# Two units projected together tile by tile, and beta carried in the exponents of a gated DeltaNet kernel

**Profile.** How to read it: one execution, slowest core, us unless ns; L and a number is a source line. 1 busy time by engine, 2 the same in 40 slices (tenths; PEclk the granted TensorE clock), 3 DMA queues, 4 the chain that set the end, 5 groups by cost and what they waited for, 6 DMA issues and landing times.

```text
span 1172.3 us, 15998 instructions; the slowest of 8 cores (1156.2 to 1172.3 us)
## 1 busy us (share of the span) xinstructions
PE 954.2 (81%) x6278; PEld 879.3 (75%) x6278; DVE 704.4 (60%) x1257; ACT 398.1 (34%) x710; POOL 221.5 (19%) x156
## 2 busy tenths in 40 slices
PE   1836999999567778846897778988878999959998
PEld 0214888888567767746887678988867999959998
DVE  4676899999344578994769887765523331063320
ACT  1247256776154444314333233422121111021110
POOL 0260101101044454203213222334100000000000
PEclk9965999999778888977998888989888999979999
DMA  9902647765667767886734543858189873949924
GB/s 279 320 3 54 215 126 246 227 220 209 162 178 205 222 159 244 243 257 166 190 87 116 183 117 119 242 160 293 55 279 360 270 243 98 345 168 289 296 82 161
DMA packets 143986, 231.15 MB, mean 197 GB/s; under 512 B 51567, under 2 KB 99815, under 8 KB 141863
## 3 DMA queue, kind: packets, MB, share of 16 engines
q1 hardware_dynamic: 141607, 221.74, 61.0%
q10 hardware_dynamic: 2304, 8.39, 2.4%
HBM read 204.70 MB, written 25.39 MB: 196 GB/s over the span
## 4 chain that ended last, share of the span: by engine, by line
PE 50%; DVE 17%; issue 12%; DMA 12%; POOL 4%; ACT 3%; SPq 2%; POOLq 0%; DVEq 0%; ACTq 0%; PEldq 0%
PE ps L500 11%; PE ps L1156 7%; PE ps L1143 7%; PE ps L1147 7%; DMA wgu<-w_units_in 3%; PE ps L932 3%; DMA xs<-xT 2%; PE ps L961 2%; PE ps L946 2%; PE ps L939 2%; DMA astg<-ada_t_in 2%; PE ps L918 2%; PE ps L510 2%; DMA astc<-ada_t_in 1%; DMA decay<-gc_scratch 1%
## 5 line engine op out<-in xcount | busy, mean ns | idle before, releaser
L500 PE MATMUL ps<-pxh,wh 128*128 128x446 f32 (+1 forms) x408 | 161.6, 396 | 30.3 <-DVE pxl L1488 30.3
L500 PE MATMUL ps<-pxl,wh 128*128 128x446 f32 (+1 forms) x408 | 152.3, 373 | 0.0
L500 PE MATMUL ps<-pxh,wl 128*128 128x446 f32 (+1 forms) x408 | 152.1, 373 | 0.0
L586 DVE SCALAR_TENSOR_TENSOR acc<-pad,small,acc 128x1332 f32<-128x1332 f32 x64 | 126.8, 1981 | 1.5
L500 PEld LDWEIGHTS ps<-pxh,wh 128*128 128x128 f32 x408 | 79.7, 195 | 43.2 <-issue 23.9
L1143 PE MATMUL ps<-wide,wgu 128*128 128x148 f32 (+1 forms) x704 | 94.9, 290 | 10.4 <-DVE wide L1127 9.9
L1143 PEld LDWEIGHTS ps<-wide,wgu 128*128 128x128 f32 x704 | 90.3, 197 | 11.1 <-DVE wide L1127 10.3
L1147 PE MATMUL ps<-wide,wgu 128*128 128x148 f32 (+1 forms) x704 | 91.4, 283 | 0.0
L381 POOL TENSOR_TENSOR wl<-wraw,wh 128x1024 fp32r<-128x1024 f32 x17 | 44.8, 2636 | 243.7 <-ACT wh L377 233.7
L1147 PEld LDWEIGHTS ps<-wide,wgu 128*128 128x128 f32 x704 | 87.7, 193 | 0.0
L500 PEld LDWEIGHTS ps<-pxl,wh 128*128 128x128 f32 x408 | 79.8, 196 | 8.4 <-issue 2.7
(11 more groups left out here) (247 smaller groups left out, 1756.3 us busy)
## 6 DMA issues: line engine op xcount, KB each, us to landing
wgu<-w_units_in SPq DMA_DIRECT2D x49, 1024.0 KB, 6.3
astg<-ada_t_in SPq DMA_DIRECT2D x53, 512.0 KB, 6.4
wdn<-w_down_in SPq DMA_DIRECT2D x16, 1408.0 KB, 11.8
k<-k_scratch SPq DMA_DIRECT2D x30, 512.0 KB, 5.8
astc<-ada_t_in SPq DMA_DIRECT2D x27, 512.0 KB, 8.0
wraw<-w_units_in SPq DMA_DIRECT2D x17, 512.0 KB, 8.0
wqb<-w_units_in ACTq DMA_DIRECT2D x16, 512.0 KB, 11.1
decay<-gc_scratch SPq DMA_DIRECT2D x15, 512.0 KB, 7.8
```

The costliest lines, as they stand in the source:

```text
L500: mm = pe.matmul(out, wt[v % 2][:, k * P:(k + 1) * P], x, start=k == 0 and n == 0, stop=k == KT - 1 and n == 2)
L586: ins = dve.scalar_tensor_tensor(a[:, :], p_[:, j:j + CV], conv_tap(kv, h, j), a[:, :], ALU.mult, ALU.add)
```

**Timings so far.**

| what | value |
|---|---|
| time, median of 2 runs | 1178.15 us (1174.69 to 1181.6) |
| profiled execution, its own time | 1174.1 us |
| its span, slowest of 8 cores | 1172.3 us (cores 1156.2 to 1172.3) |
| TensorE matmul busy | 954.2 us (81%) |
| VectorE busy | 704.4 us (60%) |
| ScalarE busy | 398.1 us (34%) |
| GpSimd busy | 221.5 us (19%) |
| 0 to 60 us: TensorE busy, DMA share | 30.3 us, 0.89 to 1.00 |
| 60 to 120 us: TensorE busy, granted clock | 29.7 us, 0.73 / 0.50 / 0.66 by 20 us |
| 500 to 540 us: TensorE busy | 16.5 us |
| chain of 15 chunks | about 538 to 840 us |

**Reference program.**

```
hin = rms_norm(h, norm_mix_w) * (1.0 + sc1) + sh1      # sh1, sc1: silu(cond) @ ada_w + ada_b
qkv = silu(dw_conv(p[..., :3 * DN_DIM], conv_w))       # p = hin @ w_in
beta = sigmoid(gates[:2]);  g = -exp(a_log) * softplus(gates[2:] + dt_bias)
...
gc = cumsum(g)                                         # in a chunk
decay_mat = where(lower, exp(gc_i - gc_j), 0)
t_mat = where(strict, beta * (k k^T) * decay_mat, 0) + eye
...
def step(S, xs):
    v_new = u_c - w_c @ S
    o = q_c @ S + qk_c @ v_new
    S = S * exp(gl_c) + k_c^T @ v_new
```

**Patch.** The head of the kernel: x is loaded first and turned first, the first modulation shifts are computed between the turns, and the scales are computed on TensorE with the weights as the stationary operand (no copy and turn afterwards). `mods_done` is signalled by halves. VectorE alone scales the tiles by the norm and cuts the low parts of the first two weight units. Units 0 and 1 are projected together, tile by tile, into six banks.

The chunks: log(beta) (with a very large negative number for tokens outside) is added to the exponents. So the decay's exponent has the bias lbeta - gc, `kdec` takes lbeta as well, `nt` is one product of two tiles, and VN is only negated, by ScalarE. The mask lets the diagonal in, so the copy of the decay with the identity added (`decay_incl`, GpSimd) goes, and the decay tile itself is stored. The state scaled by the chunk's decay (SG) moves from GpSimd to ScalarE. The inversion steps and late products are spread in another way over the chain.

```diff
-    m[K_SF], m[K_SB] = np.where(c > r, 0, FAR), np.where(c < r, 0, FAR)
+    m[K_SF], m[K_SB] = np.where(c >= r, 0, FAR), np.where(c <= r, 0, FAR)
...
-            steps(dve.tensor_scalar(y[:, :, 16:32], out[:, :, 16:32], 0.0, None, ALU.mult))
-            assert steps.n == G_LOG, steps.n
-            dve.wait_ge(g_act, 3)
...
+            dve.tensor_scalar(off, off, -1.0, -FAR, ALU.add, ALU.mult)
+            steps(dve.tensor_tensor(cols["lbeta"][:, :], cols["lbeta"][:, :], gt_[:, :], ALU.add))
+            steps(dve.tensor_tensor(cu(cols["lbeta"]), cu(cols["lbeta"]), off.rearrange("p (n x) -> p n x", x=1).to_broadcast([P, NU, HEADS]), ALU.add))
...
+            steps(dve.tensor_tensor(cols["kdec"][:, :], cols["etot"][:, :], cols["gc"][:, :], ALU.subtract))
+            dve.tensor_tensor(cols["bias"][:, :], cols["lbeta"][:, :], cols["gc"][:, :], ALU.subtract)
+            steps(dve.tensor_tensor(cols["kdec"][:, :], cols["kdec"][:, :], cols["lbeta"][:, :], ALU.add))
...
+        def proj_first_pe(pe):
+            pe.wait_ge(w_lo, 2)
+            for k in range(KT):
+                pe.wait_ge(n_lo, k + 1)
+                for v in range(2):
+                    for i, (o, w) in enumerate(PIECES):
+                        for n, (wt, lo) in enumerate(((wh, 0), (wh, 1), (wl, 0))):
+                            x = (pxlv if lo else pxhv)[:, k, o:o + w]
+                            mm = pe.matmul(bank(3 * v + i, w), wt[v][:, k * P:(k + 1) * P], x, start=k == 0 and n == 0, stop=k == KT - 1 and n == 2)
+                        if k == KT - 1:
+                            mm.then_inc(p_made, 1)
...
-                sp.wait_ge(s_["g_incl"], wins_before(u) + 1)
-                sp.dma_start(gid[wins_before(u)], gincl[:, :]).then_inc(gi_stored, 16)
+                sp.wait_ge(s_["g_exp"], u + 1)
+                sp.dma_start(gid[wins_before(u)], G[u % NG][:, :]).then_inc(gi_stored, 16)
...
-            for h in range(HEADS):
-                if h % 4 == 0:
-                    dve.wait_ge(s_["kk_made"], 2 * u + h // 4 + 1)
-                ins = dve.scalar_tensor_tensor(nt[u % 2][:, hs(h)], ps[:, 6 * HALF + h * P:6 * HALF + (h + 1) * P], colu("beta", u, h), G[u % NG][:, hs(h)], ALU.mult, ALU.mult)
+            for g in range(2):
+                dve.wait_ge(s_["kk_made"], 2 * u + g + 1)
+                ins = dve.tensor_tensor(nt[u % 2][:, gs(g)], bank(6 + g), G[u % NG][:, gs(g)], ALU.mult)
...
-            wait_state(pool, n)
-            need(pool, s_["s_made"], 2 * nst(n))
-            pool.tensor_tensor(v8(SG), v8(state_in(u)), colu("etot", u, 0, 8).rearrange("p (h x) -> p h x", x=1).to_broadcast([P, HEADS, P]),
-                               ALU.mult).then_inc(s_["sg_made"], 1)
...
+            if u not in LAST_U:
+                wait_state(act, n)
+                need(act, s_["s_made"], 2 * nst(n))
+                for h in range(HEADS):
+                    ins = act.activation(SG[:, hs(h)], state_in(u)[:, hs(h)], ACT.Copy, scale=colu("etot", u, h))
+                ins.then_inc(s_["sg_made"], 1)
...
+            for g in range(2):
+                act.wait_ge(s_["vn_made"], 2 * n + g + 1)
+                need(act, s_["su_made"], 2 * nst(n))
+                need(act, s_["o_made"], 2 * nwin(n))
+                act.activation(VN[:, gs(g)], bank(g), ACT.Copy, scale=-1.0).then_inc(s_["vn_read"], 1)
...
-            for g in range(2):
-                dve.wait_ge(s_["vn_made"], 2 * n + g + 1)
-                dve.tensor_tensor(v4(VN, g), b4(g), col4("nbeta", u, g), ALU.mult).then_inc(s_["vn_read"], 1)
...
-        LATE_N = [0, 0, 0, 0, 0, 2, 2, 2, 2, 2, 3, 3, 3, 4, 4]
+        LATE_N = [0, 2, 2, 2, 0, 1, 1, 1, 1, 3, 3, 3, 3, 3, 2]
...
-            for k in range(1, KT, 2):
-                pool.tensor_tensor(xsv[:, k, :], xsv[:, k, :], nrs[:, :], ALU.mult).then_inc(n_tp, 1)
...
+            for ks in ((0, 1), (2, 3), (4, 5, 6, 7)):
+                for k in ks:
+                    turn(k)
+                dve.wait_ge(ada_silu, 3)
+                for k in ks:
+                    shift(k)
...
-                inv_run(dve, ichain, min(o + (0, 2, 3, 4)[place], o1), min(o + (2, 3, 4, 8)[place], o1))
+                inv_run(dve, ichain, min(o + (0, 4, 8, 8)[place], o1), min(o + (4, 8, 8, 8)[place], o1))
                 for b in range(late_n(n), late_n(n + 1)):
-                    if (0, 0, 1, 3)[b - late_n(n)] == place:
+                    if (0, 1, 2)[b - late_n(n)] == place:
```

More of the change, by code:

```diff
@@ L209, in build @@
         const = put("const", N_CONST * P)
-        cols = {k: put("col_" + k, NU * HEADS) for k in ("beta", "nbeta", "gc", "kdec", "etot")}
+        cols = {k: put("col_" + k, NU * HEADS) for k in ("lbeta", "bias", "gc", "kdec", "etot")}
         srow = put("srow", D)
@@ L231, in build @@
         junk = sb("junk", D, grow_at)
-        srowc, mrow = sb("srowc", D, low + 16 * KB), sb("mrow", D, low + 20 * KB, parts=2)
-        adas = [sb(f"adas{i}", 4 * D, px_at + 16 * KB * i) for i in range(2)]
-        adac = [sb(f"adac{i}", 4 * D, px_at + 16 * KB * (2 + i)) for i in range(2)]
+        half_at = px_at + 4 * KT * TC
+        srowc = sb("srowc", D, half_at + 2 * KT * TC + 16 * KB)
+        adas = [sb(f"adas{i}", 2 * D, a + 8 * KB * o) for i, (a, o) in enumerate([(at, o) for at in (px_at, half_at) for o in range(2)])]
+        adac = [sb(f"adac{i}", 2 * D, a + 8 * KB * o) for i, (a, o) in enumerate([(at + 2 * KT * TC, o) for at in (px_at, half_at) for o in range(2)])]
+        assert 16 * KB <= 2 * KT * TC and 20 * KB <= 2 * KT * TC
         xsv = xs[:, :].rearrange("p (k t) -> p k t", k=KT)
@@ L340, in meet @@
             eng.wait_ge(phase_end, 4 * n)
-        start_loaded, x_loaded, ada_loaded = sem("start_loaded"), [sem(f"x_loaded{i}") for i in range(KT // 2)], [sem(f"ada_loaded{i}") for i in range(2)]
-        adac_loaded = [sem(f"adac_loaded{i}") for i in range(2)]
-        n_tp, x_copied, x_turned = (sem(x) for x in ("n_scaled_pool", "x_copied", "x_turned"))
+        small_loaded, const_loaded, rows_loaded = sem("small_loaded"), sem("const_loaded"), sem("rows_loaded")
+        x_loaded, ada_loaded, adac_loaded = ([sem(f"{n}{i}") for i in range(m)] for n, m in (("x_loaded", KT // 2), ("ada_loaded", 3), ("adac_loaded", 2)))
+        x_copied, x_turned = sem("x_copied"), sem("x_turned")
         n_sq, n_sum, n_rs, ln_read, n_t, n_y, n_m, n_hi, n_lo, n_win = (sem("n_" + x) for x in (
             "squares", "summed", "rstd", "sums_read", "scaled", "modulated", "masked", "hi", "cut", "window"))
-        ada_silu, ada_made, ada_copied, ada_turned, mods_self, mods_done = (sem(x) for x in (
-            "ada_silu", "ada_made", "ada_copied", "ada_turned", "mods_self", "mods_done"))
+        ada_silu, ada_made, mods_self, mods_done = (sem(x) for x in ("ada_silu", "ada_made", "mods_self", "mods_done"))
         w_loaded = [sem(f"w_loaded{i}") for i in range(2)]
@@ L454, in gates_dve @@
             steps(dve.tensor_scalar(y[:, :, 0:16], out[:, :, 0:16], -1.0, None, ALU.mult))
[L455 to L457 removed]
             sel = lambda d: sc(C_SEL + NU * d, NU).rearrange("p (n x) -> p n x", x=1).to_broadcast([P, NU, HEADS])
             cu = lambda t: t[:, :].rearrange("p (n h) -> p n h", n=NU)
[L460 to L461 removed]
+            off = ga[4][:, 0:NU]
+            dve.tensor_tensor(off, sc(C_SEL, NU), sc(C_SEL + NU, NU), ALU.add)
+            dve.tensor_tensor(cu(cols["lbeta"]), y[:, :, 0:8], sel(0), ALU.mult)
+            dve.tensor_tensor(cu(gt_), y[:, :, 8:16], sel(1), ALU.mult)
             dve.tensor_tensor(cu(gu_), s2[:, :, 16:24], sel(0), ALU.mult)
             steps(dve.tensor_tensor(cu(gb_), s2[:, :, 24:32], sel(1), ALU.mult))
[L464 to L465 removed]
+            dve.tensor_scalar(off, off, -1.0, -FAR, ALU.add, ALU.mult)
+            steps(dve.tensor_tensor(cols["lbeta"][:, :], cols["lbeta"][:, :], gt_[:, :], ALU.add))
+            assert steps.n == G_GU, steps.n
+            steps(dve.tensor_tensor(cu(cols["lbeta"]), cu(cols["lbeta"]), off.rearrange("p (n x) -> p n x", x=1).to_broadcast([P, NU, HEADS]), ALU.add))
         def gates_summed(dve):
@@ L473, in gates_summed @@
             steps(dve.tensor_copy(cols["gc"][:, :], ps[:, 7 * HALF:7 * HALF + nh]))
-            dve.tensor_tensor(cols["kdec"][:, :], cols["etot"][:, :], cols["gc"][:, :], ALU.subtract).then_inc(g_dve, 1)
-            steps.n += 1
             assert steps.n == G_GC, steps.n
+            steps(dve.tensor_tensor(cols["kdec"][:, :], cols["etot"][:, :], cols["gc"][:, :], ALU.subtract))
+            dve.tensor_tensor(cols["bias"][:, :], cols["lbeta"][:, :], cols["gc"][:, :], ALU.subtract)
+            steps(dve.tensor_tensor(cols["kdec"][:, :], cols["kdec"][:, :], cols["lbeta"][:, :], ALU.add))
+            assert steps.n == G_BIAS, steps.n
         kind = lambda v: "" if v < 0 else "g" if v == 0 else "k" if v <= HEADS else "v" if v < W_CUT else ""
@@ L491, in proj_pe @@
                     prep_pe(pe, ev(v, i - 1))
-                if v < W_CUT:
```

(129 more changed lines are left out.)

52 lines of the change are left out of this document (16 added, 36 removed).

**Estimate beforehand.** The prediction took TensorE's wait for normalised input and the state chain's steps to set the time; 15 + 6 + 33 + 4 = 58 us, of which 53 were kept, gave 1125 us (1098 to 1152).

**After the run.** Run time went down by 4.8%.

The kernel after takes 1120.26 us (median of 11 runs), the kernel before 1174.57 us (median of 10 runs beside it). The ratio is 0.9521, 95% interval 0.949 to 0.9551: about 54 us faster. In some executions of either kernel the cores of one die were granted a lower clock and the time was some per cent longer: ratios here compare the executions without it, the medians in us take in all, and rows are read on cores without it. The table puts milestones of the same core (core 0) side by side; both profiled executions had it at or within half a microsecond of the longest span.

What follows compares the result with a forecast made beforehand.

Steps and rivals of the forecast that it cites:

- the head: Start of the kernel, up to the gate sums: reordered loads and two units per tile were to give about 15 us.
- the preparation of the chunks: Stretch before the state chain: dropping the gi copy ends a 9.88 us wait on its store, counted as 6 us.
- The chain: State chain: scaling on ScalarE and inversion steps after Y, 3 us in 11 steps, 33 us; 4 us in four last.
- a risk: State chain: VN held behind other copies on in-order ScalarE, part of some 4 us lost in each of 15 steps.
- Late weights: Last four chain steps: they still wait for late weights; spreading the late products was to give 4 us.
- The other half of the argument: After the last tile: 96 matmuls, 19 us, move ahead, but little lands; gate sums await late weights and VectorE's chain.
- The 5 us kept back for the clock: Whole kernel: terms sum to 58 us, 53 kept, since a busier TensorE may be granted less clock.
- The way to slower, Z held behind SG: State chain: ScalarE, in order, holds Z behind the scaled state over 2.34 us; about 1190 us, slower at 0.04.

**Why the prediction came out, and where its terms were off.**

The prediction said 1125 us (1098 to 1152) and it measured 1120.26 us, so the direction and the sum held, in part by luck: the head gave less than its term and the preparation of the chunks more. The main cause of the outcome, as measured: the chain of 15 chunks, from its first to its last VN, fell from 292.0 to 252.6 us on core 0, 39.4 of the 58.4 us between the two profiled spans of that core. TensorE's waits ahead of the Y product fell from 33.1 to 6.6 us there, and with the waits went the low clock behind them. Three edits make this together: the new spread of VectorE's fill work, and the copies SG (the scaled state) and VN on ScalarE. With the old spread put back alone, the chain took 21.5 us more by the median over the cores and the kernel 1139.83 us; with SG back on GpSimd alone, 20.1 us more and 1130.34 us; with VN back on VectorE alone, 15.6 us more and 1134.27 us. The new spread alone in the kernel before took its time to 0.9899. That the three leave nothing of the 39 us over is not shown, as a kernel with all three undone was not run.

- **The chain, forecast 33 + 4 us.** The size was nearly right (39.4 us), but made up in another way. The forecast said 3 us in each of 11 steps. Measured, the four steps 5 to 8 gained 6.9 us each on core 0 (94.7 to 67.1 us), and the first three 2.8 us each, or 2.1 us by the medians. The 3 us left out that TensorE, after such a wait, also runs the next products slower: the Y product took 3.78 us behind a 4.19 us gap and 2.05 us behind a 0.99 us gap. The granted clock was 0.59 over the 5 us behind the gap and 1.00 where the gap was short. The Trainium skill's page "TensorE: Matmul & The Clock Gate", Part 1, says the array's clock is halved after idle time and released by activity. Behind the gaps of the chain the trace agrees; in the head it does not, as the clock stayed at 0.50 while TensorE was busy for 20.00 of 20.00 us with the scales' products.
- **What SG on ScalarE saves in a step.** SF fell from 3.05 to 1.40 us, as the forecast took it, but SI, for which it had no term, rose from 1.42 to 3.52 us in the middle steps. SI and SF together take 4.92 us, where they took 4.47 us. What brought Y forward is that the inversion steps no longer stand ahead of it (some 2.5 us a step before), and SG on ScalarE keeps SF from being slow as well: with SG back on GpSimd the two took 6.57 us and steps 5 to 8 together 11.1 us more.
- **VN on ScalarE had no term at all**; it stood only as a risk. It is what keeps the new spread from costing time where VN stands behind the fill: with VN on VectorE the first three steps took 64.0 instead of 50.0 us by the medians over the cores.
- **Late weights, forecast 4 us gained in the last four steps.** Little or nothing came: by the medians over the cores they took 78.0 us before and 76.3 us after, and on core 0 they lost 3.5 us (78.3 to 81.8 us). There VectorE waited 8.95 us for one load and then ran two late products of 3.31 and 3.38 us, where such a product takes 1.22 us in other steps, with the new state's sum behind them. GpSimd's products `ke` and `blk` ran beside the two.
- **The head, forecast 15 us, measured 8.6 us at the gate sums of core 0 and 10.7 us by the medians over the cores.** This is the step that missed most. It was said that the last tile is cut near 92 us, 17 us earlier; its cut started at 100.9 us and ended at 102.5 us, 8.2 us earlier. The forecast priced VectorE's work and the loads, and not the scales' products in their new form: 128 passes, 27.45 us of TensorE, start when the weights land at 56 us, so the square sums, which ended 15.3 us earlier, won nothing for the second half of the tiles. With three quarters of the passes left out the last cut came 13 us earlier still. The other half of the argument held: the gate sums follow the last tile by 40.8 us, as before by 41.2 us. So the weight matmuls that moved ahead of the last tile brought little, as forecast, but their number was off: it was put at 96. By the edit it can be 105, 15 more for each of the first seven tiles, and 66 more had started when the last tile was cut.
- **The preparation of the chunks, forecast 6 us, measured 13.5 us.** With GpSimd's copy of the decay tile put back, 8.2 us of these went, near the forecast. The other 5 us, perhaps of shorter `nt` products and of the store now issued ahead of the next load, were not tried apart. Putting the copy back did not lengthen the profiled execution (1113.13 against 1115.38 us), as the chain waited less for loads, so it is not shown that the copy's 8 us are part of the 54 us.
- **The 5 us kept back for the clock.** It went the other way: core 0's mean granted clock rose from 0.912 to 0.929.
- **The way to slower, Z held behind SG.** It was near: ScalarE finished SG at 610.65 us and began to copy Z at 611.35 us in the same step, with 0.69 us to spare. Its wait for Z's products fell from 74.7 us in the chain to 11.4 us.

**What to carry to other kernels.**

In a serial chain, look at what an in-order engine does between the arrival of its input and the operation that the next engine waits for, and put fill work where that operation has just been handed over, not where it is about to be. Moving fill makes another operation late, so move the fill and the operation that then stands behind it together: here each of three edits undone cost 16 to 22 us of a 39 us gain in the chain. Moving a copy to another engine also delays what stands behind it there, so look at what that then runs beside. When a short product is rewritten so that the large tile becomes the stationary operand, price its passes (0.21 us each here) and see where they stand, however few columns move.

**What the runs showed that was not expected.**

SI, a VectorE operation with two inputs in SBUF, took 1.42 us in the middle step before and 3.52 us after, when GpSimd's `ke` product (2.89 us, 2.35 us where no such operation ran beside it) came to run beside it. The row of the step before, core 3:

```profile
639.95 1.42 DVE L1049 SCALAR_TENSOR_TENSOR SI<-SA,small,SBR 128x512 f32<-128x512 f32 x2
```

So 1.65 us were won on SF, which GpSimd's SG used to run beside (3.05 to 1.40 us), and 2.1 us lost on SI in the same step. It was not SG leaving GpSimd that brought `ke` there: with SG put back on GpSimd SI still took 3.53 us. It was VN on ScalarE. `ke` waits for an exponential (`eg`) on ScalarE, and this now comes behind the two copies of VN. With VN back on VectorE, and SG on ScalarE, `ke` ran beside VN and ahead of SI, and both SI and SF were short. That kernel, core 1:

```profile
635.30 1.29 DVE L1032 TENSOR_SCALAR VN<-ps 128x512 f32<-128x512 f32 x2
635.47 2.35 POOL L868 TENSOR_TENSOR ke<-k,eg 128x1024 f32<-128x1024 f32 x1 [2.34 <-ACT eg L974]
638.93 1.42 DVE L1047 SCALAR_TENSOR_TENSOR SI<-SA,small,SBR 128x512 f32<-128x512 f32 x2
640.26 1.41 DVE L1053 SCALAR_TENSOR_TENSOR SF<-SA,small,SF 128x512 f32<-128x512 f32 x2
```

The exponential ahead of the VN copies in ScalarE's order was not tried. The Trainium skill's page "SBUF — State Buffer", section "SBUF: two separate sides", says that VectorE operations with two SBUF inputs and GpSimd operations that read SBUF exclude each other from a shared port pair, and the loser waits for the whole instruction; both SI and SF fit that.

TensorE was granted half its clock while it was busy all the time with the scales' products, whose moving operand has two columns. Windows of the kernel after, all engines of core 0:

```profile
60.00:80.00 20.00, 20.00 (x95) 20.00 (x96) 10.24 (x21) 9.52 (x12) 0.00 (x0) 0.50 0.01 4
80.00:100.00 20.00, 20.00 (x92) 18.77 (x93) 15.67 (x48) 15.23 (x20) 0.00 (x0) 0.84 0.01 1
```

In its old form, with the silu columns stationary and 512 columns moving, the same sum took 18.6 us in 32 passes while x was still loading.
